# Weight stream: two raw buffers and three split sets become four raw buffers and two split sets

### What does this kernel compute?

```python
def rmsnorm(x, g):
    xf = x.astype(jnp.float32)
    y = xf * lax.rsqrt(jnp.mean(xf * xf, axis=-1, keepdims=True) + EPS)
    return (y * g.astype(jnp.float32)).astype(x.dtype)
...
def swiglu(h, w_gate, w_up, w_down):
    return (jax.nn.silu(h @ w_gate) * (h @ w_up)) @ w_down
...
    for l in range(DEPTH):
        h = rms_norm(x, attn_norm_g[l])
        proj = h @ w_in[l]
        y_ssd = ssd_mixer(...)
        y_mla = mla_mixer(...)
        mixed = jnp.concatenate([y_ssd, y_mla.astype(y_ssd.dtype)], axis=-1) @ w_out[l]
        x = x + mixed.astype(x.dtype)
        h = rms_norm(x, xattn_norm_g[l])
        m = rms_norm(mem, mem_norm_g[l])
        x = x + memory_cross_attention(h, m, ...).astype(x.dtype)
        h = rms_norm(x, ffn_norm_g[l])
        x = x + swiglu(h, w_gate[l], w_up[l], w_down[l]).astype(x.dtype)
```

### Which lines change?

The raw buffers go from two to four and the split sets from three to two; the memory they take is the same (eight buffers of 128 x 2048 float32). A load now waits for the low half of the piece four before it, and a split waits for PE to have done the piece two before it. Both engines' programs place the split of piece p + 2, instead of p + 3, behind piece p. At the start two pieces instead of three are split ahead of the first product; the loads of the four quarters of the input and of the first four pieces no longer wait for any split, and the last quarter of the input is prepared behind the split of piece 2, which waits for PE to be done with piece 0.

```diff
--- before.py
+++ after.py
@@ -32,8 +32,7 @@
 NT = T // P
 KT = D // P
 EPS = 1e-6
-RAW = 2
-SETS = 3
+RAW = 4
 NEG = -1e30
 LRU_C = 8.0
 TWO_PI = 6.283185307179586
@@ -148,8 +147,8 @@
         xs_, ys_ = sb("x_halves", [P, KT, 2, T], F32R), sb("y_halves", [P, KT, 2, T], F32R)
         xh, xl, yh, yl = xs_[:, :, 0, :], xs_[:, :, 1, :], ys_[:, :, 0, :], ys_[:, :, 1, :]
         raw = [sb(f"w_raw{i}", [P, 2048]) for i in range(RAW)]
-        whi = [sb(f"w_hi{i}", [P, 2048], F32R) for i in range(SETS)]
-        wlo = [sb(f"w_lo{i}", [P, 2048], F32R) for i in range(SETS)]
+        whi = [sb(f"w_hi{i}", [P, 2048], F32R) for i in range(2)]
+        wlo = [sb(f"w_lo{i}", [P, 2048], F32R) for i in range(2)]
         other_half = sb("other_half", [P, 2, T])
         ident = sb("ident", [P, P])
         identb = sb("identb", [P, P], BF16)
@@ -379,9 +378,9 @@
                 for c in plans[name]:
                     for j in range(c.q):
                         p = c.p + j
-                        if p < 4:
+                        if p < RAW:
                             x_part(p)
-                        if p == 4:
+                        if p == RAW:
                             x_tokens()
 
                         wait(sp, S("lo_ready"), p - RAW + 1)
@@ -394,9 +393,9 @@
             if p >= PIECES:
                 return
             wait(act, S(f"piece_landed{p % RAW}"), 16 * (p // RAW + 1))
-            wait(act, S("piece_done"), p - SETS + 1)
+            wait(act, S("piece_done"), p - 1)
             n_ = piece_shape[p][0] * piece_shape[p][1]
-            act.activation(whi[p % SETS][:, 0:n_], raw[p % RAW][:, 0:n_], ACT.Copy).then_inc(S("hi_ready"), 1)
+            act.activation(whi[p % 2][:, 0:n_], raw[p % RAW][:, 0:n_], ACT.Copy).then_inc(S("hi_ready"), 1)
 
         def split_lo(dve, p):
 
@@ -404,7 +403,7 @@
                 return
             wait(dve, S("hi_ready"), p + 1)
             n_ = piece_shape[p][0] * piece_shape[p][1]
-            dve.tensor_tensor(wlo[p % SETS][:, 0:n_], raw[p % RAW][:, 0:n_], whi[p % SETS][:, 0:n_].bitcast(F32),
+            dve.tensor_tensor(wlo[p % 2][:, 0:n_], raw[p % RAW][:, 0:n_], whi[p % 2][:, 0:n_].bitcast(F32),
                               ALU.subtract).then_inc(S("lo_ready"), 1)
 
         agenda = {}
@@ -457,7 +456,7 @@
                     p = c.p + j
                     wait(pe, S("lo_ready"), p + 1)
                     kn, w = piece_shape[p]
-                    hi, lo = (v[p % SETS][:, 0:kn * w].rearrange("p (k n) -> p k n", n=w) for v in (whi, wlo))
+                    hi, lo = (v[p % 2][:, 0:kn * w].rearrange("p (k n) -> p k n", n=w) for v in (whi, wlo))
                     for k in range(kn):
                         kk = c.kp * j + k
                         first, last = kk == 0, kk == c.kt - 1
@@ -517,7 +516,7 @@
             then(act, first_piece[name] - 0.5)
             for c in plans[name]:
                 for j in range(c.q):
-                    split_hi(act, c.p + j + SETS)
+                    split_hi(act, c.p + j + 2)
                     then(act, c.p + j)
                 evac_act(act, name, c)
 
@@ -699,7 +698,7 @@
                 for j in range(c.q):
                     if j == c.q - 1:
                         evac_early(dve, c)
-                    split_lo(dve, c.p + j + SETS)
+                    split_lo(dve, c.p + j + 2)
                     then(dve, c.p + j)
                 evac_dve(dve, name, c)
 
@@ -1974,7 +1973,7 @@
 
             act.wait_ge(S("first_const"), 32)
             quad(0)
-            for p in range(SETS):
+            for p in range(2):
                 split_hi(act, p)
                 quad(p + 1)
             act.wait_ge(S("eps_set"), 1)
@@ -1983,7 +1982,7 @@
                 act.wait_ge(S("const"), CONSTS)
                 prep_act(act)
 
-            act_gemm(act, "hgrn", {2: [squares], 3: [lambda: n(act, "fm_full")], 6: [prep]})
+            act_gemm(act, "hgrn", {0: [lambda: quad(3)], 2: [squares], 3: [lambda: n(act, "fm_full")], 6: [prep]})
             handover(act, "hgrn")
             act_gemm(act, "lru", between(hgrn_act(act), HGRN_STEPS))
             handover(act, "lru_scan")
@@ -2083,7 +2082,7 @@
                 dve.wait_ge(S("const"), CONSTS)
                 prep_dve(dve)
 
-            dve_gemm(dve, "hgrn", {2: [stats], 3: [lambda: row_dve(dve)], 6: [prep]})
+            dve_gemm(dve, "hgrn", {0: [lambda: quad(3)], 2: [stats], 3: [lambda: row_dve(dve)], 6: [prep]})
             handover(dve, "hgrn")
             dve_gemm(dve, "lru", between(hgrn_dve(dve), HGRN_STEPS))
             handover(dve, "lru_scan")
```

### What does the profiler show before the change?

One profiled execution on the slowest core, in us unless ns is written; L12 is line 12 of the kernel. 1 busy time (PEld: TensorE's weight loads), 2 busy tenths in 40 slices (PEclk: granted clock), 3 DMA queues, 4 the chain that ended last, 5 costly groups with the idle time before them and its releaser, 6 DMA issues.

```text
span 3820.4 us, 42108 instructions
## 1 busy us (share of the span) xinstructions
PE 3565.9 (93%) x18030; PEld 3009.5 (79%) x18030; DVE 2083.0 (55%) x2106; ACT 1684.0 (44%) x1879; POOL 19.3 (1%) x35
## 2 busy tenths in 40 slices
PE   7997899999899987998999999999779799999999
PEld 6886778878777765777888888887658688888887
DVE  5467557544555644445555555575355465455554
ACT  5423454355445444444443434444444454344343
POOL 0000000000000000000000000000000000000000
PEclk9998999999999998999999999999889999999999
DMA  5543454544444522443555555554225345555554
GB/s 209 198 144 125 148 183 172 181 172 166 168 168 175 182 88 79 155 167 114 185 193 190 187 188 188 187 183 165 69 84 191 110 167 187 196 187 185 191 187 165
DMA packets 88267, 628.71 MB, mean 165 GB/s; under 512 B 10001, under 2 KB 10257, under 8 KB 13201
## 3 DMA queue, kind: packets, MB, share of 16 engines
q1 hardware_dynamic: 85104, 611.75, 44.9%
q0 software_dynamic: 2976, 14.27, 1.1%
HBM read 623.88 MB, written 2.10 MB: 164 GB/s over the span
## 4 chain that ended last, share of the span: by engine, by line
PE 86%; DVE 7%; ACT 4%; DMA 1%; issue 1%; DVEq 1%; POOL 0%; ACTq 0%; PEldq 0%; POOLq 0%
PE G L487 23%; PE G L479 16%; PE G L481 15%; PE G L480 15%; PE G L488 11%; DVE w_lo L407 2%; ACT w_hi L399 1%; PE M L738 1%; PE M L740 1%; ACT arena L992 1%; PE M L1054 1%; ACT M L775 1%; DMA w_raw<-in_s_ssd 0%; PE M L1101 0%; DVE small L979 0%
## 5 line engine op out<-in xcount | busy, mean ns | idle before, releaser
L407 DVE TENSOR_TENSOR w_lo<-w_raw,w_hi 128x2048 fp32r<-128x2048 f32 (+1 forms) x585 | 1328.7, 2271 | 1443.1 <-ACT w_hi L399 1442.6
L399 ACT ACTIVATE w_hi<-w_raw 128x2048 fp32r<-128x2048 f32 (+1 forms) x585 | 1111.1, 1900 | 1840.6 <-PE G L481 945.9
L487 PE MATMUL G<-x_halves,w_hi 128*128 128x512 f32 (+1 forms) x3744 | 1333.2, 401 | 26.1 <-DVE w_lo L407 14.9
L488 PE MATMUL G<-x_halves,w_lo 128*128 128x256 f32 (+1 forms) x3744 | 1054.7, 282 | 0.0
L487 PEld LDWEIGHTS G<-x_halves,w_hi 128*128 128x128 f32 (+1 forms) x3744 | 707.5, 189 | 202.3 <-issue 14.9
L479 PE MATMUL G<-w_hi,y_halves 128*128 128x512 f32 x1792 | 706.2, 394 | 38.0 <-DMA arena<-in_b_w_i 13.8
L488 PEld LDWEIGHTS G<-x_halves,w_lo 128*128 128x128 f32 (+1 forms) x3744 | 710.9, 190 | 0.2
L481 PE MATMUL G<-w_hi,y_halves 128*128 128x512 f32 x1792 | 700.5, 391 | 0.0
L480 PE MATMUL G<-w_lo,y_halves 128*128 128x512 f32 x1792 | 700.4, 391 | 0.0
L479 PEld LDWEIGHTS G<-w_hi,y_halves 128*128 128x128 f32 x1792 | 338.5, 189 | 111.1 <-issue 17.0
L481 PEld LDWEIGHTS G<-w_hi,y_halves 128*128 128x128 f32 x1792 | 338.3, 189 | 71.3
(11 more groups left out here) (364 smaller groups left out, 2194.2 us busy)
## 6 DMA issues: line engine op xcount, KB each, us to landing
w_raw<-in_s_up SPq DMA_DIRECT2D x176, 1024.0 KB, 4.8
w_raw<-in_s_down SPq DMA_DIRECT2D x88, 1024.0 KB, 4.8
w_raw<-in_s_ssd SPq DMA_DIRECT2D x40, 1024.0 KB, 4.8
w_raw<-in_s_hgrn SPq DMA_DIRECT2D x32, 1024.0 KB, 4.8
w_raw<-in_s_gate SPq DMA_DIRECT2D x32, 1024.0 KB, 4.8
w_raw<-in_s_mlstm SPq DMA_DIRECT2D x32, 1024.0 KB, 4.8
w_raw<-in_s_mlstm_gate SPq DMA_DIRECT2D x32, 1024.0 KB, 4.8
w_raw<-in_s_out SPq DMA_DIRECT2D x32, 1024.0 KB, 4.8
```

What stands on the lines that cost most here:

```text
L399: act.activation(whi[p % SETS][:, 0:n_], raw[p % RAW][:, 0:n_], ACT.Copy).then_inc(S("hi_ready"), 1)
L407: dve.tensor_tensor(wlo[p % SETS][:, 0:n_], raw[p % RAW][:, 0:n_], whi[p % SETS][:, 0:n_].bitcast(F32), ALU.subtract).then_inc(S("lo_ready ...
L487: pe.matmul(o, hi[:, k, f], x2, start=first, stop=False, skip_group_check=True)
L488: mm = pe.matmul(o[:, 0:T], lo[:, k, f], x2[:, 0:T], start=False, stop=last, skip_group_check=True)
```

### What were the times without the change?

| | |
|---|---|
| time, median of 3 runs | 3822.23 us (3821.54 to 3822.49) |
| profiled execution | 3822.23 us, span 3820.4 us |
| granted TensorE clock, mean | 0.969 |
| busy: PE, PEld | 3565.9 us (93%), 3009.5 us (79%) |
| busy: VectorE, ScalarE | 2083.0 us (55%), 1684.0 us (44%) |
| chain that ended last: PE, VectorE, ScalarE, DMA | 86%, 7%, 4%, 1% |
| low halves (L407), 585 | 1328.7 us busy, mean 2271 ns |
| high halves (L399), 585 | 1111.1 us busy, mean 1900 ns |
| sum of the two halves of a chunk on VectorE (L620), 119 | 80.5 us busy, mean 677 ns |
| memory | 628.71 MB, mean 165 GB/s; DMA engines busy 45% with the stream's queue |
| a 1 MB piece, issue to landing, median | 4.8 us |

### What was expected?

PE was taken to bound the stream of weight pieces where the change acts. Losses of 12, 20 and 4 us less 14 us given back made +22 us, so 3844 us, range 3812 to 3890.

### Faster or slower?

The edit cost 0.93% of the run time.

The changed kernel took 3860.53 us (median of 6 runs, 3855.91 to 3860.84) against 3823.19 us (6 runs, 3821.54 to 3829.45): a ratio of 1.0093, with a 95% interval of 1.0082 to 1.0105, or 37 us more. Its profiled execution took 3853.48 us, less than the median of its runs, so the two traces (spans of 3851.7 us and 3820.4 us) show 31 us of the 37. The mean granted TensorE clock is 0.966 against 0.969 in the traces; the executions of the changed kernel near its median have 0.963 or 0.964.

What follows compares the result with a forecast made beforehand.

Steps and rivals of the forecast that it cites:

- The price of a piece and the slack: Feed-forward weight pieces: ready 4.25 us after release, one per 5.66 us; slack falls from 7 to 1.4 us, nothing lost there.
- The 14 us given back by deeper loads: Four raw buffers let loads run further ahead, giving back 14 us of PE's 14.9 us of waits for a low half.
- The 12 us for the convolutions: 20 convolution chunks: VectorE's adding, scaling and eight taps make the next low half about 0.6 us late, 12 us in all.
- The 20 us for the scans and attention: Later scan and attention steps: an estimated loss of 20 us.
- The 4 us for the start and the ple products: Last input quarter now follows a split that waits for PE, plus half pieces of the ple products: 4 us lost.
- The share of splits that wait for PE: ScalarE waited for PE ahead of 295 + 234 of 585 splits; only some 36 to 56 others can pay.

### Why the forecast had the direction right and the parts of the sum wrong

The change makes the kernel slower, by 37 us (3823.19 to 3860.53). The main cause is the loss of the third split set, with the order of work that goes with it. Without it PE holds one split piece instead of two when a split begins, and in the gate and convolution stages something stands ahead of that split on ScalarE or VectorE. With two split sets and the raw buffers back at two, the kernel took 3860.49 us, the same as with four. Moving the squares of the gate stages (the products that gate the per-layer inputs) and the taps of the convolutions behind the next split took back 18.3 us with two sets (to 3842.28 us), while the same moves with three sets cost 4.9 us (3825.35 to 3830.3 us). Half of the loss is thus shown by experiment to be these late splits. The other half is placed by traces alone: the start adds about 5 us and was not tried by itself, and of the rest some lies in the gate and attention stages and some in a slightly lower granted clock (0.963 to 0.966 against 0.969), whose cause stays open.

*The price of a piece and the slack* were right. The prediction took 4.25 us for a split, 5.66 us for a piece and about 1.4 us of slack, and held that the feed-forward layers lose nothing. The trace after has the same 5.65 us between releases. Over the first feed-forward layer the lag, by which a VectorE instruction ends later than the same one in the kernel before, stays at 28.7 us.

*The 14 us given back by deeper loads* were wrong. The step that failed is the reading of a row: in the kernel before, PE's 14.9 us of idle time ahead of products, ended by a low half, was taken for many waits that loads could shorten. The waits show it as one wait of 14.9 us, that of the first product of the program, and it stands in the trace after too (14.8 us). With two split sets, four raw buffers instead of two cut ScalarE's waits for a landing from 60.8 us to 2.9 us, and neither PE's waits for low halves (61.7 and 61.4 us) nor the time moved. The Trainium skill, "Trainium Kernel Development and Optimization", section Best Practices, asks to double-buffer so that DMA and compute overlap. Here two raw buffers did as well as four, 3860.49 us against 3860.53 us, both with two split sets.

*The 12 us for the convolutions* (20 chunks at 0.6 us) were near in size, in part by luck: the stages with convolutions, mlstm, ssd0 and ssd1, grew the lag by 3.2, 8.5 and 3.8 us, 15.5 us in all. The mechanism, eight taps ahead of the next low half, is as forecast, and where a single chunk made PE wait, it waited 0.6 to 0.8 us. But only six single chunks did so, three in mlstm, one in ssd0 and two in ssd1. What the term left out is that ssd0 defers two chunks to the same piece: PE waits 4.32 us there at once, and then runs at a granted clock of 0.56 for 6.8 us, about 3.0 us more.

*The 20 us for the scans and attention* were put in the wrong place. Between the mlstm stage and the end of the second ple product, with the mLSTM steps in between, the lag rose by 3.0 us (14.8 to 17.8) and fell back, so that 0.6 us were left; over the attention of the first layer it grew by 1.3 us. The gate stages, which the forecast named nowhere, took 9.7 us by the same reading: ScalarE has to wait for VectorE's addition before it squares the new residual, so its next high half came 8.0 us after the one ahead instead of 5.4 us. The kernel before has the same 8.0 us, and with three sets PE did not wait for it. With the squares behind the next split the kernel took 9.7 us less (3850.8 us). The share of splits that wait for PE says how often a split is late, not by how much or where.

*The 4 us for the start and the ple products* were about right in size (5.0 us), for another reason in part. The last input quarter did come later (PE waits 3.2 us for it instead of 0.8), but by 57 us the lag was down to 1.4 us. The rest comes when the preparation of constants holds ScalarE and VectorE: PE waits 11.2 us instead of 5.9. The stretches that end with the ple products added 0.3 and 0.6 us.

So 3844 us came from losses of 36 us, near the measured 37 by luck, since members of that sum were misplaced, less a gain of 14 us that does not exist.

### What carries over to other kernels?

The depth of a buffer is worth what the steps between release and refill can overrun: here one piece of PE work less the chain of two splits, 5.65 - 4.25 = 1.4 us, with two sets, and one more piece with three. Look at each engine of that chain for the longest step that stands ahead of its next refill, above all one that waits for another engine, and put it behind the refill before taking a set away. Before counting a wait as something to gain, look how many waits it is, and whether the engine at the end of the chain stood still for it.
